# A decoder layer with hierarchical experts: picks from contiguous normalized rows, regrouped mixer stages and loads, and another reading order in the tail

**Trace summary.** How to read it: one execution, slowest core, us unless ns; L and a number is a source line. 1 busy time by engine, 2 the same in 40 slices (tenths; PEclk the granted TensorE clock), 3 DMA queues, 4 the chain that set the end, 5 groups by cost and what they waited for, 6 DMA issues and landing times.

```text
span 578.3 us, 7283 instructions
## 1 busy us (share of the span) xinstructions
PE 507.7 (88%) x2676; PEld 292.1 (51%) x2676; DVE 288.2 (50%) x716; ACT 150.0 (26%) x372; POOL 77.9 (13%) x127
## 2 busy tenths in 40 slices
PE   0489899979999998999999999999797997777982
PEld 0435474435656655455579555555453553343430
DVE  4597667794747465454564257233031322213285
ACT  2401134334425271122132322222021221111221
POOL 5000000000100000001110422222121222111101
PEclk9999989999999998999999999999798999999997
DMA  8996899732950005791018899999999999999883
GB/s 287 377 347 231 284 348 349 248 116 67 283 233 2 1 1 218 309 368 50 1 73 314 320 420 398 413 415 405 399 415 415 394 414 417 403 372 419 334 322 145
DMA packets 57838, 163.72 MB, mean 283 GB/s; under 512 B 10238, under 2 KB 13839, under 8 KB 50890
## 3 DMA queue, kind: packets, MB, share of 16 engines
q1 hardware_dynamic: 46632, 147.95, 67.2%
q0 software_dynamic: 6048, 12.21, 5.7%
q10 hardware_dynamic: 5122, 3.08, 1.8%
HBM read 154.96 MB, written 16.58 MB: 297 GB/s over the span
## 4 chain that ended last, share of the span: by engine, by line
PE 66%; DMA 17%; SPq 7%; DVE 4%; issue 2%; ACT 1%; ACTq 1%; POOL 1%; POOLq 0%; DVEq 0%
PE ps L1611 21%; PE ps L1890 11%; PE ps L1789 10%; DMA ring<-in_w_up 9%; PE ps L1903 5%; DMA early<-in_w_up 3%; PE ps L1839 3%; DMA xres<-in_x 2%; DMA wide<-y_rows 2%; PE ps L1879 2%; SPq L506 2%; SPq L514 1%; SPq L512 1%; PE ps L1815 1%; SPq L510 1%
## 5 line engine op out<-in xcount | busy, mean ns | idle before, releaser
L1611 PE MATMUL ps<-ring,hreg 128*128 128x512 f32 (+1 forms) x320 | 132.5, 570 | 4.6 <-ACT early L832 2.5
L1611 PEld LDWEIGHTS ps<-ring,hreg 128*128 128x128 f32 x320 | 61.6, 197 | 66.4 <-issue 57.7
L1480 DVE TENSOR_TENSOR turned<-turned,ps 64x256 f32<-64x256 f32 x33 | 13.9, 423 | 131.3 <-ACT turned L964 131.2
L1890 PE MATMUL ps<-ring,proj 128*64 128x256 f32 x288 | 67.6, 389 | 9.7 <-DMA ring<-in_w_up 9.5
L1891 PE MATMUL ps<-ring,proj 128*64 128x256 f32 x288 | 67.6, 389 | 0.0
L1890 PEld LDWEIGHTS ps<-ring,proj 128*64 128x64 f32 x288 | 38.9, 139 | 31.0 <-DMA ring<-in_w_up 10.5
L1039 DVE SCALAR_TENSOR_TENSOR wide<-wide,csil 128x512 f32<-128x512 f32 x72 | 49.1, 745 | 6.3 <-DMA wide<-in_ada_w 6.3
L964 ACT ACTIVATE turned<-ps 64x256 f32<-64x256 f32 x33 | 12.4, 377 | 139.9 <-PE ps L1891 139.9
L706 POOL DMA_INDIRECT y_rows<-proj,hreg x31 | 30.9, 996 | 111.8 <-DVE proj L1486 111.8
L652 POOL TENSOR_TENSOR rstd<-ssq,halfm 128x1 f32<-128x1 f32 (+1 forms) x13 | 10.0, 767 | 228.1 <-DVE ssq L1375 138.1
L1891 PEld LDWEIGHTS ps<-ring,proj 128*64 128x64 f32 x288 | 38.9, 139 | 0.0
(11 more groups left out here) (340 smaller groups left out, 810.8 us busy)
## 6 DMA issues: line engine op xcount, KB each, us to landing
wide<-in_ada_w SPq DMA_DIRECT2D x24, 1024.0 KB, 9.9
ring<-in_w_gate SPq DMA_DIRECT2D x17, 1024.0 KB, 20.5
ring<-in_w_up SPq DMA_DIRECT2D x17, 1024.0 KB, 23.7
ring<-in_w_down SPq DMA_DIRECT2D x17, 1024.0 KB, 23.7
wide<-in_w_down SPq DMA_DIRECT2D x10, 1024.0 KB, 17.4
ring<-in_w_in SPq DMA_DIRECT2D x4, 2048.0 KB, 8.1
proj<-in_w_gate SPq DMA_DIRECT2D x5, 1024.0 KB, 21.3
proj<-in_w_up SPq DMA_DIRECT2D x5, 1024.0 KB, 24.9
```

The costliest lines, as they stand in the source:

```text
L1480: dve.tensor_tensor(eact[u % 2], sg[u % 2], ps[2 + u % 2][TILE:P, 0:F], ALU.mult).then_inc(e_act, 1)
L1611: mm = pe.matmul(ps[bank_of(st)][:, 0:CW[ch]], hT[:, k, b * P:(b + 1) * P], win_sb[ch][:, k, :], start=k == 0, stop=k == KD - 1)
L1890: pe.matmul(ps[bank][0:TILE, 0:F], hx[k], w_cols(w, 0, k), start=k == 0, stop=k == KD - 1)
```

**Starting point.**

| what | value |
| --- | --- |
| time, median of 3 runs | 579.31 us (577.73 to 581.16) |
| the profiled execution's own time, and its span | 580.07 us, 578.3 us |
| busy: TensorE, VectorE, ScalarE, GpSimd | 507.7, 288.2, 150.0, 77.9 us |
| bytes moved by DMA, mean rate | 163.72 MB, 283 GB/s |
| chain that ended last: TensorE, DMA, SyncE's queue, VectorE | 66%, 17%, 7%, 4% |

**Reference program.**

```python
def reference(x, c, positions, ada_w, ada_b, ...):
    c_act = jax.nn.silu(c)
    mod = (c_act @ ada_w[l] + ada_b[l])[:, None, :]
    sh_a, sc_a, gt_a, sh_f, sc_f, gt_f = jnp.split(mod, 6, axis=-1)
    h = rmsnorm(x, norm_mix_g[l]) * (1.0 + sc_a) + sh_a
    proj = h @ w_in[l]
    g_q, g_k, g_v, g_g, g_a, s_q, s_k, s_v = jnp.split(proj, split_pts, axis=-1)
    o_gla = gla_mixer(g_q, g_k, g_v, g_g, g_a, ...)
    o_swa = swa_sink_mixer(s_q, s_k, s_v, swa_sinks[l], cos, sin)
    mix = jnp.concatenate([o_gla, o_swa], axis=-1) @ w_out[l]
    x = x + gt_a * mix
    h = rmsnorm(x, norm_ffn_g[l]) * (1.0 + sc_f) + sh_f
    y = hier_moe(h.reshape(B * S, D), w_grp[l], b_grp[l], w_exp[l], b_exp[l],
                 w_gate[l], w_up[l], w_down[l]).reshape(B, S, D)
    x = x + gt_f * y
    return rmsnorm(x, final_norm_g)

def hier_moe(h, w_grp, b_grp, w_exp, b_exp, w_gate, w_up, w_down):
    # top-1 of 4 groups, then top-2 of its 8 experts; combine holds the two weights of a token
    for gi in range(N_GROUPS):
        a = jnp.einsum('td,edf->tef', h, w_gate[gi])
        u = jnp.einsum('td,edf->tef', h, w_up[gi])
        act = jax.nn.silu(a) * u * combine[:, gi, :, None]
        out = out + jnp.einsum('tef,efd->td', act, w_down[gi])
    return out
```

**Patch.** In the mixer, modulation 10 is taken after two more projections, the first half of output projection (0, 0) is taken before the first transposes of the mixed rows, and the router's weights and biases are loaded by ScalarE's queue late in the mixer, with a semaphore of their own. The normalized rows of all four blocks get a place each (blocks 2 and 3 in the space of the SWA output) and are written in the order in which k is outermost; `pick` writes plain ones, and `first` multiplies them by the normalized rows, which it reads as contiguous 128 columns, in place of the residual rows at a stride of 8. The gathered rows keep this order, so the transposes of a tile read contiguous columns too. `first` (3, 1) goes behind the ids of block 3, and VectorE writes the gather ids before it turns tile 0. SyncE starts the loads of slots 4 and 5 after the output projection, and only two of these six wait for more; the down product of tile 0 goes ahead of the turn of tiles 2 and 3. In the tail the rows are read in another order, and the first-choice rows of block 2 are weighted and added on TensorE; the gain of the final norm is loaded somewhat sooner.

```diff
--- before.py
+++ after.py
@@ -82,7 +82,7 @@
...
             ([] if last else [("attn_turn", n + 1)]) + [("attn_value", n), ("gla_scores", n)] +
-            ([("gate_scale", 0), ("mix_turn", 0)] if last else [("attn_score", n + 1)]) + [("gla_output", n)] +
+            ([("gate_scale", 0), ("out_proj", 0, 0, 4), ("mix_turn", 0)] if last else [("attn_score", n + 1)]) + [("gla_output", n)] +
             ([] if last else [("attn_exp", n + 1)]))
@@ -94,9 +94,9 @@
...
      ("proj", 2, 2), ("mod", 9), ("attn_score", 0), ("attn_exp", 0), ("ada_sum", 10), ("ada_sum", 11),
-     ("proj", 2, 3), ("mod", 10)] +
-
-    _projected(0, ("proj", 3, 0), ("proj", 3, 1), [("mod", 11)]) + _projected(1, ("proj", 3, 2), ("proj", 3, 3)) +
+     ("proj", 2, 3)] +
+
+    _projected(0, ("proj", 3, 0), ("proj", 3, 1), [("mod", 10), ("mod", 11)]) + _projected(1, ("proj", 3, 2), ("proj", 3, 3)) +
     _projected(2, ("proj", 4, 0), ("proj", 4, 1)) + [("gate", 0), ("gate", 1)] +
@@ -109,12 +109,12 @@
...
      ("x_turn", 3), ("places", 2), ("pick", 2), ("first", 0, 1), ("rows", 3),
-     ("router", 3), ("ids", 2), ("first", 1, 0), ("first", 1, 1), ("first", 2, 0), ("first", 2, 1),
-     ("count", 3), ("pick", 3), ("first", 3, 0), ("first", 3, 1), ("places", 3), ("ids", 3)]
+     ("router", 3), ("first", 1, 0), ("first", 1, 1), ("ids", 2), ("first", 2, 0), ("first", 2, 1),
+     ("count", 3), ("pick", 3), ("first", 3, 0), ("places", 3), ("ids", 3), ("first", 3, 1)]
 )
...
 X_BANK = [4, 5, 6, 3, 4, 5, 6, 4]
-SMALL = 16 * 9
+SMALL = 16 * 5
 CONSTS = 46
@@ -328,7 +328,8 @@
...
             sem(n) for n in ('kept_marked', 'kept_turned', 'kept_ready', 'y_mixed'))
-        first_picked = sem('first_picked')
+        first_picked, router_in = (
+            sem(n) for n in ('first_picked', 'router_in'))
         w_in_v = w_in.rearrange("l (k p) n -> p (l k) n", p=P)
@@ -368,7 +369,8 @@
...
-        xn = hreg[:, 0:2 * D].rearrange("p (a d) -> p a d", a=2)
+        xn = [hreg[:, 0:D].rearrange("p (a n) -> p a n", a=2), hreg[:, D:2 * D].rearrange("p (a n) -> p a n", a=2),
+              proj[:, 0:2, CSQ:CSK], proj[:, 2:4, CSQ:CSK]]
         xT = hreg[:, 2 * D:3 * D].rearrange("p (k t) -> p k t", k=KD)
@@ -423,7 +425,8 @@
...
         by_place = [proj[:, a, CQ:CV] for a in range(2)]
-        weight2 = [turned[:, (6 + b) * P:(7 + b) * P] for b in range(NB)]
+        weight1_2 = turned[:, 6 * P:7 * P]
+        weight2 = {b: turned[:, (6 + b) * P:(7 + b) * P] for b in (2, 3)}
@@ -534,14 +537,15 @@
...
             sp.wait_ge(out_proj_done, 2 * NB)
-            sp.wait_ge(x1_done, 2 * NB)
-            sp.wait_ge(xn_ready, NB)
-            for b in range(NB):
-                sp.wait_ge(h_stored[b], 16)
             gates(4, 4)
             downs(4, 4)
-            gates(5, 5)
             downs(5, 5)
+            sp.wait_ge(x1_done, 2 * NB)
+            sp.dma_start(part[5][1], up_v[5]).then_inc(w_sem[5], 16)
+            for b in range(2):
+                sp.wait_ge(h_stored[b], 16)
+            sp.wait_ge(places_ready, NB)
+            sp.dma_start(part[5][0], gate_v[5]).then_inc(w_sem[5], 16)
@@ -556,10 +560,9 @@
...
             def read_rows():
-                for b in range(NB):
-                    for r in range(2):
-                        sp.dma_start(y_sb[b][r], y_rows[r * SEQ + b * P:r * SEQ + (b + 1) * P, :])\
-                            .then_inc(y_in[r][b], 16)
+                for b, r in ((0, 0), (0, 1), (1, 0), (1, 1), (3, 0), (2, 0), (2, 1), (3, 1)):
+                    sp.dma_start(y_sb[b][r], y_rows[r * SEQ + b * P:r * SEQ + (b + 1) * P, :])\
+                        .then_inc(y_in[r][b], 16)
@@ -802,12 +805,12 @@
...
                         few(fcol[:, 2, :], norm_ffn_g.rearrange("l (p k) -> p (l k)", k=KD))
-                    elif after == ("proj", 0, 2):
-                        few(wr[:, :, 0:NG], w_grp.rearrange("l (p k) n -> p (l k) n", k=KD))
-                        few(wr[:, :, NG:], w_exp.rearrange("l (p k) n -> p (l k) n", k=KD))
-                    elif after == ("proj", 0, 3):
-                        few(br[:, 0:NG], b_grp[0:1, :].broadcast_to([P, NG]))
-                        few(br[:, NG:], b_exp[0:1, :].broadcast_to([P, NE]))
+                    elif after == ("proj", 3, 1):
+                        act.dma_start(wr[:, :, 0:NG], w_grp.rearrange("l (p k) n -> p (l k) n", k=KD)).then_inc(router_in, 16)
+                        act.dma_start(wr[:, :, NG:], w_exp.rearrange("l (p k) n -> p (l k) n", k=KD)).then_inc(router_in, 16)
+                    elif after == ("proj", 3, 3):
+                        act.dma_start(br[:, 0:NG], b_grp[0:1, :].broadcast_to([P, NG])).then_inc(router_in, 16)
+                        act.dma_start(br[:, NG:], b_exp[0:1, :].broadcast_to([P, NE])).then_inc(router_in, 16)
                     elif after == ("mod", 5):
@@ -932,12 +935,12 @@
...
                     act.wait_ge(rstd2, b + 1)
-                    if b >= 2:
-                        act.wait_ge(h_stored[b - 2], 16)
-                    act.activation(xn[:, b % 2, :], xres[:, b, :], ACT.Identity, scale=rstd[:, 8 + b:9 + b])\
-                        .then_inc(xn_ready, 1)
+                    act.activation(xn[b].rearrange("p a (k q) -> p a k q", k=4),
+                                   xres[:, b, :].rearrange("p (q a k) -> p a k q", a=2, k=4), ACT.Identity,
+                                   scale=rstd[:, 8 + b:9 + b]).then_inc(xn_ready, 1)
                     act.wait_ge(xn_ready, b + 1)
-                    act.dma_start(h_rows[b * P:(b + 1) * P, :], xn[:, b % 2, :]).then_inc(h_stored[b], 16)
+                    act.dma_start(h_rows[b * P:(b + 1) * P, :].rearrange("t (a n) -> t a n", a=2), xn[b])\
+                        .then_inc(h_stored[b], 16)
                 elif kind == "gla_output":
@@ -979,9 +982,8 @@
...
                         act.activation(by_place[a], ps[a][:, :], ACT.Copy).then_inc(kept_ready, 1)
-
-            act.wait_ge(e_gate_up, KEPT[0])
-            act.dma_start(fin_g, final_norm_g.unsqueeze(0).broadcast_to([P, D])).then_inc(fg_in, 16)
+                    act.dma_start(fin_g, final_norm_g.unsqueeze(0).broadcast_to([P, D])).then_inc(fg_in, 16)
+
             act.wait_ge(extra_ready, 2)
@@ -1134,6 +1136,7 @@
...
                     dve.wait_ge(fill_out, 2 * 16)
+                    dve.wait_ge(router_in, 4 * 16)
                     link(dve.tensor_tensor(wsh, wr[:, :, :], sh_c.unsqueeze(2).broadcast_to([P, KD, NR]), ALU.mult))
@@ -1328,7 +1331,7 @@
...
                         dve.tensor_scalar(picked[:, b, a * TILE:(a + 1) * TILE], qnext[:, :], here[:, a:a + 1],
-                                          rstd[:, 8 + b:9 + b], ALU.is_equal, ALU.mult).then_inc(first_picked, 1)
+                                          None, ALU.is_equal).then_inc(first_picked, 1)
                 elif kind == "places":
@@ -1351,7 +1354,6 @@
...
                         dve.tensor_copy(xrun[:, 2, :], ps[2][:, 0:NE]).then_inc(router_step, 1)
-                        turn(0, 0, 5)
                 elif st == ("ids", NB - 1):
@@ -1359,6 +1361,7 @@
...
                             .then_inc(ids_ready, 1)
+                    turn(0, 0, 5)
                     dve.tensor_scalar(scat_ids, ps[4][:, NE:2 * NE], 2.0, halves[:, 1:2], ALU.mult, ALU.add)\
@@ -1472,7 +1475,8 @@
...
             def spread_weights():
-                for b in range(NB):
+                link(dve.tensor_scalar(weight1_2, ident[:, :], topw[:, 0, 2:3], None, ALU.mult))
+                for b in (2, 3):
                     link(dve.tensor_scalar(weight2[b], ident[:, :], topw[:, 1, b:b + 1], None, ALU.mult))
@@ -1481,6 +1485,9 @@
...
                 dve.wait_ge(e_down, n + 1)
+                if n == 0:
+                    dve.wait_ge(h_stored[2], 16)
+                    dve.wait_ge(h_stored[3], 16)
                 if used:
@@ -1489,9 +1496,11 @@
...
                 product(n, n)
+                if n == 1:
+                    give(0, 0, 0)
                 if n == GROUPS[GROUP[n]][-1] and GROUP[n] + 1 < NP:
                     turn(GROUP[n] + 1, (GROUP[n] + 1) % 2)
-                if n and n not in KEPT:
+                if n > 1 and n not in KEPT:
                     give(n - 1, (n - 1) % OUTS, (n - 1) // OUTS)
@@ -1534,7 +1543,7 @@
...
-                return (4 * b + 2 if b < EARLY_SUMS else 2 * EARLY_SUMS + 2 * b) + i + 1
+                return {0: 2, 1: 6, 3: 8}[b] + i + 1
@@ -1558,10 +1567,11 @@
...
                     cols = slice(512 * i, 512 * (i + 1))
-                    dve.wait_ge(y1_added, summed(b, i))
+                    if b != 2:
+                        dve.wait_ge(y1_added, summed(b, i))
                     dve.wait_ge(y_mixed, 2 * b + i + 1)
-                    dve.tensor_tensor(xres[:, b, cols], y_sb[b][0][:, cols], ps[MIX_BANKS[b][i]][:, :], ALU.add)\
-                        .then_inc(y2_added, 1)
+                    dve.tensor_tensor(xres[:, b, cols], xres[:, b, cols] if b == 2 else y_sb[b][0][:, cols],
```

(28 more changed lines are left out.)

**Predicted.** It took TensorE's chain of waits up to the experts, then the expert weight stream starting with the first tile, as the bound. 8.2 - 1.5 + 7.3 + 1.1 + 1.0 = 16.1 us gave 563, said as 564 us, range 558 to 571.

**After the run.** New time over old: 0.9866, so faster.

The kernel after takes 572.04 us (median of 8 runs, 570.2 to 574.92) where the kernel before took 580.12 us on the same chip (8 runs, 576.77 to 582.76). The ratio is 0.9866 with a 95% interval of 0.9839 to 0.9894: faster by 1.3%, where 564 us was forecast, and outside the range of 558 to 571. The profiled spans are 578.3 us and 569.0 us, 9.3 us apart where the medians are 8.1 us apart.

The account below looks back on a forecast made before the run.

Parts of the forecast that it names:

- 7.3 us for the picks: Picks of rows ahead of the experts: contiguous normalized rows save up to 8.5 us over 64 records, counted as 7.3.
- late marks of VectorE: At the picks: VectorE's marks for the fourth block come late, so 7.3 us is counted of up to 8.5.
- The mixer's waits: Mixer, ahead of the experts: three TensorE waits of 3.0, 2.5 and 2.7 us removed, together 8.2, less 1.5 charged.
- charge of 1.5 us for the router's loads: Mixer: the router's loads can hold ScalarE's queue for 5.6 us, of which 1.5 is charged against the gain.
- the sum of 16.1 us: Whole kernel: 8.2 - 1.5 + 7.3 + 1.1 + 1.0 = 16.1 us of gain, so 563 us.
- gains nothing by itself: Expert weight stream: reloading slots 4 and 5 earlier gains nothing by itself, since the next load waits for tile 0.
- the strongest way to slower: Picks not shortened, router loads cost 5.6 us, early stream delays row stores and first gathers 8 us: about 583; slower 0.03.
- The down product: Experts: putting the first down product ahead of eight transposes frees its slot 1.1 us sooner.
- The tail's gain: Tail: VectorE loses one sum of two 0.75 us pieces, waits for TensorE's new products take some back: 1.0 us.

**Why the forecast of 564 us was too low.**

**Main cause.** The gain of 1.3% comes mainly from two parts, and each needs the other. The picks of rows for the first experts read their weights contiguously (192 ns for a load instead of 334, records 121 ns apart instead of 240), which brings the first expert tile 7.45 us forward; and two weight slots are reloaded earlier, so that the stream of expert weights comes forward with that tile (295.12 us instead of 303.86). With the rows at a stride of 4 elements again, in SBUF and in the gathered rows, and the rest kept, the kernel took 579.19 us where the kernel before took 580.62. With the early reload undone and the picks contiguous it took 576.72 us, about half of the gain. The forecast counted 7.3 us for the picks. The number was right, in part because two misses offset each other: it expected up to 8.5 us and took off 1.2 for late marks of VectorE, but records came 121 ns apart and not 107, and TensorE shows no wait for the marks.

**The mixer's waits: 6.7 us forecast, nothing found. This is the step that failed, and it is the largest part of the 6.8 us by which the sum of 16.1 us exceeded the 9.3 us between the profiled spans.** The forecast added up the waits that the change takes from TensorE (3.0, 2.7 and 2.5 us) less a charge of 1.5 us for the router's loads. The waits did leave their places. But what TensorE waits for next comes from VectorE, whose queue had gained nothing: ahead of the scaling of block 0's probabilities it has the same 18.09 us of work in both kernels, with two modulation sums of about 6 us each in it. Before the change VectorE was about 0.9 us ahead of TensorE there; the chain of waits, on which the forecast rested, names only the engine that comes last. After it TensorE came to the transposes of the probabilities 7.5 us earlier and VectorE only 3.4, and a new wait of 3.3 us opened; another of 2.9 us opened ahead of the bias matmul, and a third of 2.8 us for earlier modulation sums. The first pick started 0.85 us earlier in the profiled execution, but this execution was 1.77 us ahead before any changed instruction; from there to the first pick it took 251.0 us, where the kernel before took 250.1. (So the forecast is 7.6 us off here, partly hidden by the head start.) With all three old waits put back it took 250.0 us, and the whole kernel 573.43 us against 572.04, a difference within the noise. With one of VectorE's two sums moved behind the scaling, the wait of 3.3 us was gone, the first pick started 3.8 us earlier, and the kernel took 568.16 us, ratio 0.9778 (0.9717 to 0.9839). So the pace there was VectorE's, and the waits removed were slack in front of the next wait.

**The granted clock.** Work behind the new waits of 3.3 and 2.9 us also ran slower: 8.58 us instead of 6.87 and 12.00 instead of 10.30, at a mean granted clock of 0.82 and 0.80 in the 8 us around each. With idle matmuls in both waits the clock there was 1.00, the two took 6.88 and 10.30 us, and the stretch from the transposes to the end of the output projection took 164.2 us instead of 167.6. The Trainium skill, page "TensorE: Matmul & The Clock Gate", section "HAM oscillation — how this bites in real kernels", says that waits which leave TensorE idle bring its clock down, and advises an order of work in which it stays warm; this trace agrees, 1.00 with the gaps filled against 0.82 and 0.80, though two waits of this size in other runs kept the full clock. So a wait that is only moved can take more than its length.

**The router's loads.** A charge of 1.5 us was made for them, in fear of 5.6 us. They held ScalarE's queue for 0.66 and 0.68 us in the new place. The charge was too high; the gain that it was set against was not there.

**The early reload of two weight slots: "gains nothing by itself" was wrong.** With SyncE waiting for all four row stores again the kernel took 576.72 us, ratio 0.9934 against 0.9866: 4 us by the ratios, 4.7 by the medians (not on top of the picks' 7.45: they reach the end only if the stream starts early too). Behind the first tile the stream of weights has no idle time, so its start is on the path to the end, once the picks no longer hold the tile back. The forecast had this as a condition (the end moves with the first tile as long as the stream starts with it) and then priced the part that fulfils it at zero. The early stream also had a price that the strongest way to slower had named: the last row store took 11.0 us instead of 3.6 with the stream held back, and the first gathered tile came 1.7 us late. The 1.45 us by which the stretch from slot 0's reload to the last weights grew (202.17 to 203.62 us) are not part of that price: with the stream held back it took 207.88 us.

**The down product and the tail.** With the first down product moved ahead of eight transposes, slot 0's reload is issued 1.24 us sooner behind the first tile (1.1 forecast); no run undid it, but the 10.92 us of this stretch came again in four of five further runs that keep it, where the kernel before took 12.16. The tail's gain (1.0 forecast) is not shown. From the last weights to the end it was 47.07 us before and 45.86 after, but it was 45.8 to 48.0 us in six profiled executions with the new tail, the kernel after among them, and in four of these six longer than before.

**Left open.** What the tail's new order is worth, and why it differs by 2.2 us between executions. With VectorE's sum moved, 3.35 of the 3.8 us that the first pick gained were still there when the last weights landed; the profiled span kept 1.2 because this execution had one of the long tails, the medians 3.9.

**What to carry to other kernels.**

A wait taken from one engine is worth only the lead that the engine feeding its next wait can match: follow that engine's own queue to the next meeting point before adding up waits. Lay out what TensorE loads as weights contiguously, even if the engine that writes it pays for the stride: here 1 us more on ScalarE for each row block brought the first tile 7.4 us forward. Where a weight stream never rests behind a point, whatever lets it start earlier is on the path as soon as the work at that point is ready. Before two traces are compared stage by stage, see how far apart the two executions already are ahead of the first changed instruction: here it was 1.77 us, twice the 0.85 us that the mixer seemed to gain.

**What the hardware showed.**

- A weight load of 128x128 float32 took 192 ns contiguous, 329 ns at a stride of 16 bytes and 334 ns at 32 bytes: the price was not graded by the stride.
- ScalarE's pass over 128x1024 float32 took 1.13 us with contiguous reads or reads in runs of four elements, and 2.13 us at a stride of 8 elements.
- A wait of about 3 us on TensorE was followed by a lower granted clock in some executions only: behind the same wait of 3.3 us the mean clock of the next stretch was 0.82 in the kernel after, and 1.00 with the strided picks; behind the wait of 2.9 us it was 0.80 in the kernel after, and 1.00 with VectorE's sum moved.
- A store of 512 KB issued into the running weight stream (400 GB/s and more) took 11.0 us to land; in the same kernel with the stream held back it took 3.6 us, and in the kernel before 2.7 us.
